# An eighth slot in a ring of expert weights, the second pass written out, and sixteen tokens turned by one transpose

## The edit

The ring gets an eighth slot, 2 MB of the work buffer (columns 2304 to 6400), and runs on through the experts by one running number of the chunk: a chunk waits for the release of the chunk eight before it. The first load of the new slot waits until the tokens have been placed and the first gather is done. The buffer of the 128 tokens moves to columns 1280 to 2304. The 16 tokens over 128 arrive as a block of 128 partitions (token and eighth of the row) by 128 columns, turned by one transpose in place of eight. The loop of the second pass on TensorE and on the loading queue is written out.

```diff
-NMSLOT = 7
+NMSLOT = 8
+SHARED = 7
...
+        CHUNKS = 3 * FCH
+
+        def wslot(n):
+            if n % NMSLOT == SHARED:
+                return work[:, 2304:2304 + SLOT]
+            i = slots[n % NMSLOT]
+            return big[:, i * SLOT:i * SLOT + SLOT]
...
-        xtk = work[:, 2304:3328]
+        xtk = work[:, 1280:2304]
...
-        xtk_rest = work[0:EXTRA, 3328:4352]
+        xtk_rest = tail[:, place_at + 224:place_at + 352]
...
+            def let_go(n):
+
+                it, c = divmod(n, CHUNKS)
+                if c >= 2 * FCH:
+                    sp.wait_ge(e_o, FCH * it + (SHARED + c - 2 * FCH + 1))
+                elif c % 2:
+                    sp.wait_ge(e_gu, NFE * it + 4 * (c // 2 + 1))
+                else:
+                    sp.wait_ge(e_g, FCH * it + (c // 2 + 1))
...
+                for c in range(CHUNKS):
+                    n = CHUNKS * it + c
+                    if n >= NMSLOT:
+                        let_go(n - NMSLOT)
+                    elif n < SHARED:
+                        sp.wait_ge(e_o, n + 1)
                     else:
-                        sp.wait_ge(e_gu, NFE * it + 4 * ((c - NMSLOT) // 2 + 1))
-                    put_in(j, g)
...
+                        sp.wait_ge(s_place, 6 * 16)
+                        sp.wait_ge(e_gat, 1)
...
-                gp.dma_start(xtk_rest, rows[bass.ds(row + P, EXTRA), :]).then_inc(e_tok, 16)
+                gp.dma_start(xtk_rest, rows[bass.ds(row + P, EXTRA), :].rearrange("r (k c) -> k r c", k=KD)).then_inc(e_tok, 16)
...
-                for k in range(KD):
-                    last = tp(bank(2, EXTRA, EXTRA * k), xtk_rest[:, 128 * k:128 * k + 128], ident[0:EXTRA, 0:EXTRA])
-                last.then_inc(e_gat, 1)
+                tp(bank(2, P), xtk_rest, ident).then_inc(e_gat, 1)
...
-                pe.wait_ge(e_in[c % NMSLOT], 48 * it + 16 * (c // NMSLOT + 1))
+                n = CHUNKS * it + c
+                pe.wait_ge(e_in[n % NMSLOT], 16 * (n // NMSLOT + 1))
...
-                with pe.Fori(0, NE) as e:
+                for e in range(NE):
```

More of the change, by code:

```diff
@@ L53 @@
 NSLOT = 4
-NMSLOT = 7
+NMSLOT = 8
+SHARED = 7
 MIX = 14336
-TAIL = NMSLOT * SLOT
+TAIL = SHARED * SLOT
 BCOLS = 5 * 128
@@ L289, in build @@
         slots = (slot_at("qkv_c", 2), slot_at("c_cache", 0), 4, 5, 6, slot_at("out_c", 0), slot_at("out_c", 1))
-        def wslot(c):
-            n = slots[c % NMSLOT]
-            return big[:, n * SLOT:n * SLOT + SLOT]
+        CHUNKS = 3 * FCH
[4 more added lines that the diff above has]
+            return big[:, i * SLOT:i * SLOT + SLOT]
         act_a = z[:, 0:FCH * 256].rearrange("p (j n) -> p j n", j=FCH)
@@ L318, in build @@
         x_last, squares = wslot(1)[0:NS, 2048:3072], wslot(1)[:, 3072:4096]
-        cnt_i = work[0:1, 2 * D + 8:2 * D + 16].bitcast(I32)
+        cnt_i = tail[0:1, KD * CAP + 2 * NT + 272:KD * CAP + 2 * NT + 280].bitcast(I32)
         htok = [work[:, 4608:4608 + D], work[:, 4608 + D:4608 + 2 * D], o_or_q[:, 0:D]]
@@ L590, in _ @@
             wo = t_in["w_moe_out"][0].rearrange("e (f p) m -> p e f m", p=P)
-            def expert_loads(it, e):
[L594 to L608, removed]
-                    else:
-                        sp.wait_ge(e_gu, NFE * it + 4 * ((c - NMSLOT) // 2 + 1))
-                    put_in(j, g)
[L612 to L615, removed]
-                    else:
-                        sp.wait_ge(e_g, FCH * it + (j + 1))
-                    put_out(q)
@@ L620, in pass_body @@
-            def pass_body(it0):
-                with sp.Fori(0, NE) as e:
-                    expert_loads(it0 + e, e)
+            def let_go(n):
[6 more added lines that the diff above has]
+                    sp.wait_ge(e_g, FCH * it + (c // 2 + 1))
+            def expert_loads(it, e):
+                for c in range(CHUNKS):
[4 more added lines that the diff above has]
+                        sp.wait_ge(e_o, n + 1)
+                    else:
+                        sp.wait_ge(s_place, 6 * 16)
+                        sp.wait_ge(e_gat, 1)
+                    if c < 2 * FCH:
+                        j, g = c // 2, c % 2
+                        src = wi[:, e:e + 1, :, g * FE + 512 * j:g * FE + 512 * j + 512].rearrange("p a k m -> p (a k) m")
+                        sp.dma_start(wslot(n).rearrange("p (k m) -> p k m", k=KD), src).then_inc(e_in[n % NMSLOT], 16)
+                    else:
+                        q = c - 2 * FCH
+                        src = wo[:, e:e + 1, 4 * q:4 * q + 4, :].rearrange("p a f m -> p (a f) m")
+                        sp.dma_start(wslot(n).rearrange("p (f m) -> p f m", f=4), src).then_inc(e_in[n % NMSLOT], 16)
@@ L631, in _ @@
             with sp.If(npass > 1):
-                with sp.Fori(1, npass) as p_:
-                    pass_body(NE * p_)
+                for e in range(NE):
+                    expert_loads(NE + e, e)
             for t, (t0, n) in enumerate(TILES):
@@ L1356, in ffn_in @@
                 for j in range(FCH):
-                    w = [wslot(2 * j + g).rearrange("p (k m) -> p k m", k=KD) for g in range(2)]
+                    w = [wslot(CHUNKS * it + 2 * j + g).rearrange("p (k m) -> p k m", k=KD) for g in range(2)]
                     if cols:
@@ L1379, in narrow_out @@
                     pe.wait_ge(e_tc, FCH * it + (q + 1))
-                    w = wslot(q).rearrange("p (f m) -> p f m", f=4)
+                    w = wslot(CHUNKS * it + 2 * FCH + q).rearrange("p (f m) -> p f m", f=4)
                     for i in range(4):
@@ L1832, in expert @@
                 tokens_copy(it + p_ + 2)
-                act.wait_ge(e_o, FCH * it + (FCH + NMSLOT))
+                act.wait_ge(e_o, FCH * it + (FCH + SHARED))
                 if again:
@@ L2362, in expert @@
                 tokens_copy(it + p_ + 2)
-                dve.wait_ge(e_o, FCH * it + (FCH + NMSLOT))
+                dve.wait_ge(e_o, FCH * it + (FCH + SHARED))
                 if again:
```

## The program it belongs to

```python
D_MODEL, N_EXPERTS, TOP_K, F_EXPERT = 1024, 8, 2, 3584

def swiglu(h, w_in, w_out):
    gu = h @ w_in                      # 1024 -> 2 * 3584
    f = w_out.shape[0]
    return (jax.nn.silu(gu[..., :f]) * gu[..., f:]) @ w_out

def moe_swiglu(h, w_router, b_router, w_in, w_out):
    logits = jnp.einsum('btd,de->bte', h, w_router) + b_router
    top_v, top_i = lax.top_k(logits, TOP_K)
    gates = jax.nn.softmax(top_v, axis=-1)
    dense_gate = jnp.sum(jax.nn.one_hot(top_i, N_EXPERTS) * gates[..., None], axis=-2)
    out = jnp.zeros(h.shape)
    for e in range(N_EXPERTS):
        out = out + dense_gate[..., e:e + 1] * swiglu(h, w_in[e], w_out[e])
    return out
```

## The kernel as it stood

| what | value |
|---|---|
| median of three runs | 1946.71 us (1945.92 to 1959.38) |
| profiled execution | 1951.7 us, span 1950.2 us |
| TensorE busy | 1711.2 us, 88% of the span |
| chain that ended last | TensorE 68%, DMA 16%, the issuing queue 9% |
| experts, in order | wide, narrow, narrow, wide, narrow, wide, narrow, narrow |
| wide experts begin and end | 899.8 to 1050.8, 1267.2 to 1450.4, 1550.4 to 1703.1 us |
| narrow experts begin and end | 1050.8 to 1267.2, 1450.4 to 1550.4, 1703.1 to 1909.0 us |
| loads of expert weights | 168, each 2048 KB; 19.6 to 20.5 us from issue to landing |

### Profiler output for the unedited kernel

How to read it: one execution, slowest core, us unless ns; L and a number is a source line. 1 busy time by engine, 2 the same in 40 slices (tenths; PEclk the granted TensorE clock), 3 DMA queues, 4 the chain that set the end, 5 groups by cost and what they waited for, 6 DMA issues and landing times.

```text
span 1950.2 us, 29053 instructions
## 1 busy us (share of the span) xinstructions
PE 1711.2 (88%) x12350; PEld 1193.6 (61%) x12350; DVE 371.4 (19%) x1127; ACT 316.5 (16%) x942; POOL 100.8 (5%) x179
## 2 busy tenths in 40 slices
PE   5998989999999997978999877699998699997672
PEld 3556666767777745768975444299545399453431
DVE  2134333230000216541100101001001011010102
ACT  2223333220000124521000100000001000010102
POOL 1012110000000001001000000000000000000001
PEclk9999989999999997878999999999999899999996
DMA  9445878473434678344789999997769998899992
GB/s 347 169 141 197 283 286 279 166 259 130 138 104 125 242 190 272 108 164 148 287 319 320 396 392 388 402 374 274 265 226 391 397 386 311 313 387 403 383 403 99
DMA packets 259983, 529.73 MB, mean 272 GB/s; under 512 B 8297, under 2 KB 67353, under 8 KB 259714
## 3 DMA queue, kind: packets, MB, share of 16 engines
q1 hardware_dynamic: 248402, 496.67, 70.9%
q0 software_dynamic: 11440, 30.99, 4.9%
HBM read 506.13 MB, written 21.50 MB: 271 GB/s over the span
## 4 chain that ended last, share of the span: by engine, by line
PE 68%; DMA 16%; SPq 9%; DVE 2%; ACT 2%; issue 2%; POOL 0%; POOLq 0%; DVEq 0%
PE ps L1345 16%; PE ps L1220 9%; DMA big<-in_w_moe_in 8%; PE ps L1404 8%; PE ps L803 8%; DMA big<-in_w_moe_out 6%; PE ps L1327 6%; SPq L597 5%; PE ps L863 3%; DMA big<-in_w_ada 2%; PE ps L1241 2%; PE ps L769 2%; SPq L601 1%; PE ps L965 1%; PE ps L870 1%
## 5 line engine op out<-in xcount | busy, mean ns | idle before, releaser
L1345 PE MATMUL ps<-big 128*128 128x128 f32 (+1 forms) x2688 | 316.1, 282 | 22.5 <-DMA big<-in_w_moe_in 17.6
L1345 PEld LDWEIGHTS ps<-big 128*128 128x128 f32 x2688 | 315.6, 194 | 24.4 <-issue 24.4
L1327 PE MATMUL ps<-big 128*64 128x256 f32 x2240 | 258.7, 387 | 56.3 <-DMA big<-in_w_moe_in 51.6
L1327 PEld LDWEIGHTS ps<-big 128*64 128x64 f32 x2240 | 162.1, 139 | 146.9 <-DMA big<-in_w_moe_in 58.5
L1220 PE MATMUL ps<-work,big 128*128 128x288 f32 x704 | 172.8, 409 | 2.7 <-ACT work L1511 2.7
L1511 ACT ACTIVATE gqkv<-ps 128x144 f32<-128x144 f32 (+1 forms) x238 | 67.7, 311 | 616.9 <-PE ps L1345 309.1
L1384 PE MATMUL ps<-big,z 128*64 128x512 f32 x560 | 127.9, 598 | 42.2 <-DMA big<-in_w_moe_out 42.2
L1220 PEld LDWEIGHTS ps<-work,big 128*128 128x128 f32 x704 | 134.7, 192 | 40.3 <-issue 3.0
L2360 DVE TENSOR_TENSOR z<-ps,gqkv 128x256 f32<-128x256 f32 x224 | 68.9, 334 | 462.9 <-ACT gqkv L1511 462.9
L1404 PE MATMUL ps<-big,z 128*128 128x512 f32 x336 | 152.7, 602 | 2.2 <-DVE z L2360 2.2
L1384 PEld LDWEIGHTS ps<-big,z 128*64 128x64 f32 x560 | 38.1, 136 | 122.3 <-issue 69.4
(11 more groups left out here) (325 smaller groups left out, 1377.6 us busy)
## 6 DMA issues: line engine op xcount, KB each, us to landing
big<-in_w_moe_in SPq DMA_DIRECT2D x112, 2048.0 KB, 19.6
big<-in_w_moe_out SPq DMA_DIRECT2D x56, 2048.0 KB, 20.5
big<-in_w_ada SPq DMA_DIRECT2D x24, 2048.0 KB, 9.2
big<-in_w_ffd_in SPq DMA_DIRECT2D x22, 1024.0 KB, 7.7
big<-in_w_ffd_out SPq DMA_DIRECT2D x8, 1408.0 KB, 6.9
big<-in_cache_b_k SPq DMA_DIRECT2D x4, 2048.0 KB, 7.9
big<-in_cache_mla_ckv SPq DMA_DIRECT2D x64, 128.0 KB, 2.4
big<-in_cache_b_v SPq DMA_DIRECT2D x4, 2048.0 KB, 16.6
```

The source lines that it names most:

```text
L1327: last = mm(ps[64 * a:64 * a + 64, 512 * b + 256 * g:512 * b + 256 * g + 256], hsel[:, k, 0:NARROW], w[:, k, 256 * a:256 * a + 256], start ...
L1345: last = mm(bank(b, cols, 256 * g), w[g][:, k, 128 * i:128 * i + 128], hsel[:, k, 0:cols], start=(k == 0), stop=(k == KD - 1))
```

## On the chip

Change in run time: -1.1%.

The changed kernel takes 1929.16 us (median of four runs, 1925.69 to 1936.86) against 1949.68 us for the kernel before in the same comparison: a ratio of 0.9894, 95% interval 0.9865 to 0.9923, so 1.06% faster. The profiled execution took 1925.69 us with a span of 1924.2 us.

The account below looks back on a forecast made before the run. The prediction took TensorE to bound the wide experts and transfers at 382 to 395 GB/s the narrow stretches. 1946.7 us less 16 for the eighth slot and 1.4 for the transpose gave 1929.3, forecast as 1929 us, range 1923 to 1938.

Parts of the forecast that it names:

- What bounds the experts: In the experts: TensorE limits wide ones (busy 151.98 of 152.70 us), transfers at 382 to 395 GB/s limit narrow stretches after about 31 us.
- The price of a chunk: In the three narrow stretches: each ends one chunk's transfer time earlier, 5.3 to 5.5 us, about 16 us together.
- Where the chunk is gained: At the end of each wide expert: the eighth slot leaves one chunk more, 2.097 MB, in the ring.
- Whether the ring fills again in time: In the third wide expert, the tightest: 24.9 chunks moved, 28.8 possible at 395 GB/s, so one more fits.
- The single transpose: In each wide expert: one transpose for eight takes about 0.5 of 0.59 us off the path, 1.4 us in all.
- The way to a slower kernel: In the narrow rests, 428 us: more transfers in flight lower 395 GB/s by 6%, costing 26 us; slower by over 1%: 0.04.
- The sum: For the whole kernel: 1946.7 - 16 - 1.4 = 1929.3 us, 0.9% faster, just short of the 1% bound.
- within 1%: For the whole kernel: a time changed by no more than 1%, chance 0.61; faster by over 1% had 0.35.

## Looking back

### Why the prediction was right, and which terms were off

In this part, a chunk is one 2 MB load of expert weights, a wide expert is one with more than 64 tokens, a narrow one has up to 64, and a narrow stretch is the narrow experts between two wide ones or after the last. Its rest is what follows its first 31 us, in which TensorE uses up the chunks loaded ahead.

The main cause of the gain: each time a wide expert ends, the eighth slot has one chunk more of the next, narrow experts' weights in it or on its way, and the three narrow stretches, which run at the rate of the transfers, end 5.6 us earlier each. With the ring put back to seven slots and all else kept, the narrow stretches took 519.7 us in place of 503.0, and the kernel 1944.56 us, 0.9984 of the time before.

- **What bounds the experts.** The prediction took wide experts as limited by TensorE and narrow ones as limited by transfers at 382 to 395 GB/s. This holds: with six, seven and eight slots the three wide experts took 488.2, 487.3 and 488.3 us in sum, and the rests of the first and last narrow stretches ran at 396 and 382 to 383 GB/s each time.
- **The price of a chunk.** Predicted 5.3 to 5.5 us for each of three narrow stretches, about 16 us; measured 16.7 us from seven to eight slots and 17.1 from six to seven.
- **Where the chunk is gained.** Predicted: while a wide expert keeps TensorE busy. With eight slots of which only seven could be filled by a wide expert's releases, the stretches took 520.6 us and the kernel 0.999 of the time before, so eight slots in the starved stretches alone bring nothing; beside the third wide expert 24.8 chunks were moved, as with seven slots (25.0). With all eight filled in wide experts and seven used in narrow ones, 8.6 of 16.7 us stayed; the rest was lost mostly in the first part of each narrow stretch, where the first load came a chunk later (in the first stretch the transfers ran at 132 in place of 273 GB/s over 6 us, and it took 2.1 us more).
- **Whether the ring fills again in time.** Predicted from the third wide expert, which begins with an empty ring: 24.9 chunks moved before, room for 28.8 at 395 GB/s. After, it moved 358 GB/s times 152.7 us, 26.1 chunks, and the last narrow stretch became 5.5 us shorter (205.9 to 200.4), as much as a chunk.
- **The single transpose.** Predicted 0.5 us in each wide expert, 1.4 in all. The row went from 0.59 to 0.11 us, and the matmuls behind it took 0.19 us less as well. From the first transpose to the end of the expert the three wide experts took 29.14, 41.13 and 29.13 us before and 28.45, 40.45 and 28.45 after, and these last three again with seven and with six slots. So the term is 2.05 us and was set too low. The sums of the wide experts (489.1 and 488.3 us) hide it, because the part ahead of the transposes, which the change leaves alone, took 389.7 us in sum before and 391.0 after; in six traces it lies between 389.7 and 391.6.
- **The way to a slower kernel** that was named, a lower rate with more transfers under way, did not come: 396 GB/s with eight slots, 395 before.
- **The sum.** 16 + 1.4 us off 1946.7 gave 1929.3; measured 1929.16. That they meet to 0.2 us is luck: with a fourth run the kernel before stands at 1949.68 us, so the gain is 20.5 us and not 17.4. The ring gave 16.7 and the transpose 2.05 us in place of 16 and 1.4. With the rest of the change 2.4 us more came off the first two narrow stretches (522.1 us before, 519.7 with seven slots), for which the prediction had no term. About 1.9 of these 2.4 us stand in the first 31 us of the two stretches: the transfers ran there at 352 and 350 GB/s before, and at 361 to 366 in four traces of the changed code (with eight, seven and six slots, and with eight of which a wide expert could fill only seven); 12 GB/s over 31 us is 0.37 MB, 0.9 us at 396 GB/s in each. So it is hardly the spread between two traces, though the kernel before has but one. Which part of the change brings it stays open. The gain is 1.06%, with an interval that reaches to both sides of the 1% bound; "within 1%" had been given the larger chance, 0.61 against 0.35.

The Trainium skill, Perfetto Trace Analysis, section "Identifying Performance Opportunities" ("Optimization Strategy"), says that a kernel can have several regimes with different most-contended engines, and that interleaving them may help. The trace agrees: the eighth slot moves a part of the transfer-bound regime into the TensorE-bound one, 26.1 chunks in place of 24.9 beside the third wide expert. The same section says that the same gap repeating on an engine can mean that there is no room for the next tile. Here the repeated gaps of TensorE were waits for transfers, and the slot did not shorten them but made them fewer: 70 of 1.7 us on average with seven slots and the rest of the change kept, 55 of 1.8 us with eight.

### What to carry to other kernels

Where stretches limited by compute and stretches limited by transfers alternate, a slot more in the ring is worth one chunk's transfer time at each change from the first to the second, 5.6 us for 2 MB here, provided that the compute-bound stretch has the spare transfer time to fill it; each wide expert here had it, and no run shows what the slot is worth where it is missing. Count the changes and multiply, not the chunks or the waits of the starved stretch. More slots did nothing here for the rate of a queue that is already full, 396 GB/s in the rest of the first narrow stretch with six, seven and eight.

### What was not expected

- The code ahead of the experts, the same but for the place of one small buffer, took from 891.7 us (the changed kernel) to 903.7 us (its form with seven slots) in single traces, and 893.8 to 897.8 us in the others. Of the 26.0 us between the two spans, 6.1 us were of this kind. One trace against one trace can't be read to better than this without cutting it into stretches.
- Giving up the eighth slot in the narrow experts alone cost about half of its gain, 8.1 of 16.7 us. The queue is not full when a wide expert ends (333 GB/s in the last 50 us of the third one in the changed kernel), so a delay of one release, 3.6 us, is seen at once as an idle queue (a DMA share of 0.54 against 0.82 in the first 6 us), while later in the stretch the rate is the same with seven as with eight (396 and 382 GB/s in the rests of the first and last).
- With the part of the change that is not the slot the transfers ran faster at the start of the first two narrow stretches: 352 and 350 GB/s over 31 us before, 364 and 362 with seven slots and the rest of the change kept, while in the third the rate was 365 in both. Why is not shown.
